# Hybrid decoder layer on eight cores: norm sums in two banks, an early log table, earlier last sums and later panel waits

**Profiler page.** How to read it: one execution, slowest core, us unless ns; L and a number is a source line. 1 busy time by engine, 2 the same in 40 slices (tenths; PEclk the granted TensorE clock), 3 DMA queues, 4 the chain that set the end, 5 groups by cost and what they waited for, 6 DMA issues and landing times.

```text
span 1984.7 us, 30032 instructions; the slowest of 8 cores (1976.6 to 1984.7 us)
## 1 busy us (share of the span) xinstructions
PE 1861.2 (94%) x12348; PEld 1158.3 (58%) x12348; DVE 482.6 (24%) x996; ACT 295.2 (15%) x545; POOL 126.1 (6%) x188
## 2 busy tenths in 40 slices
PE   2469999999999999999899999999999999999996
PEld 1236665466666666665456666666666666666654
DVE  1323331052122211245401011220112320110336
ACT  4221011321111111113401100001000001001121
POOL 1110000000100001000000000000000000000000
PEclk9659999999999999999999999999999999999998
DMA  9998676384666666864056556434433444434605
GB/s 248 167 165 146 109 114 102 55 152 87 107 115 120 116 118 116 166 176 77 9 97 116 104 88 116 77 64 76 73 59 65 75 80 76 73 66 83 107 1 181
DMA packets 54406, 205.64 MB, mean 104 GB/s; under 512 B 3648, under 2 KB 6080, under 8 KB 53760
## 3 DMA queue, kind: packets, MB, share of 16 engines
q0 software_dynamic: 45824, 174.07, 51.6%
q1 hardware_dynamic: 8016, 28.73, 4.4%
q10 hardware_dynamic: 432, 0.91, 0.2%
HBM read 367.92 MB, written 9.84 MB: 190 GB/s over the span
## 4 chain that ended last, share of the span: by engine, by line
PE 90%; DMA 8%; DVE 1%; ACT 1%; issue 1%; POOL 0%; DVEq 0%; SPq 0%; ACTq 0%; POOLq 0%
PE PS L273 84%; DMA ring<-w_ada 3%; PE PS L400 3%; DMA MISC<-w_in 2%; DMA R<-xT 1%; PE PS L293 1%; DMA ring<-w_in 1%; PE PS L305 1%; DMA ring<-w_fi 0%; DVE R L1087 0%; PE PS L356 0%; PE PS L472 0%; PE PS L328 0%; PE PS L416 0%; DVE SCR L1030 0%
## 5 line engine op out<-in xcount | busy, mean ns | idle before, releaser
L273 PE MATMUL PS<-R,ring 128*128 128x363 bf16 (+2 forms) x10048 | 1573.6, 319 | 13.7 <-DMA ring<-w_fi 4.8
L273 PEld LDWEIGHTS PS<-R,ring 128*128 128x128 bf16 x10048 | 983.1, 98 | 587.7 <-issue 28.3
L1038 DVE TENSOR_TENSOR R<-PS,MISC 128x363 bf16<-128x363 f32 (+1 forms) x132 | 70.7, 536 | 576.8 <-PE PS L273 576.5
L731 ACT ACTIVATE MISC<-PS 128x363 f32<-128x363 f32 (+1 forms) x132 | 62.2, 472 | 668.7 <-PE PS L273 668.6
L960 DVE TENSOR_TENSOR R<-PS,R 128x363 f32<-128x363 f32 (+1 forms) x96 | 51.3, 534 | 288.2 <-PE PS L273 287.6
L273 PE MATMUL PS<-R 128*128 128x363 bf16 (+1 forms) x768 | 121.2, 318 | 0.0
L984 DVE SCALAR_TENSOR_TENSOR R<-PS,modT,R 128x363 f32<-128x363 f32 x128 | 76.2, 596 | 163.3 <-PE PS L273 162.1
L273 PEld LDWEIGHTS PS<-R 128*128 128x128 bf16 x768 | 75.1, 98 | 43.3
L678 ACT ACTIVATE R<-PS 128x363 f32<-128x363 f32 (+1 forms) x96 | 45.4, 473 | 307.7 <-PE PS L273 307.7
L1117 POOL DMA_DIRECT2D ring<-w_fi x44 | 31.4, 714 | 626.5 <-PE PS L273 515.9
L1117 POOL DMA_DIRECT2D ring<-w_ada x48 | 34.4, 718 | 541.5 <-PE PS L273 345.4
(11 more groups left out here) (105 smaller groups left out, 550.6 us busy)
## 6 DMA issues: line engine op xcount, KB each, us to landing
ring<-w_ada POOLq DMA_DIRECT2D x48, 1024.0 KB, 10.9
ring<-w_fi POOLq DMA_DIRECT2D x44, 1024.0 KB, 8.8
ring<-w_in POOLq DMA_DIRECT2D x35, 1024.0 KB, 11.1
R<-xT SPq DMA_DIRECT2D x4, 2180.0 KB, 24.4
R<-xT SPq DMA_DIRECT2D x8, 1088.0 KB, 38.8
ring<-w_pab POOLq DMA_DIRECT2D x16, 512.0 KB, 11.8
ring<-w_fo POOLq DMA_DIRECT2D x8, 1024.0 KB, 8.8
ring<-w_fm POOLq DMA_DIRECT2D x8, 768.0 KB, 7.0
```

What stands on the lines that cost most here:

```text
L273: ins = pe.matmul(PS[:, b, 0:n], lhsT=pan[:, k, i * 128:(i + 1) * 128], rhs=rhs[:, k, o0:o0 + n], start=k == 0, stop=k == nk - 1)
L731: act.activation(out=K.sg[:, j % 2, o0:o0 + n], in_=PS[:, K.bank_of[("gate", j, t)], 0:n], func=AF.Silu).then_inc(*K.evA.done(("gate", j, t)))
L1038: dve.tensor_tensor(out=K.actb[:, slot, o0:o0 + n], in0=PS[:, K.bank_of[("up", j, t)], 0:n], in1=K.sg[:, j % 2, o0:o0 + n], op=ALU.mult).t ...
```

**Old kernel.**

| | us |
|---|---|
| time, median of 3 runs (lowest to highest) | 2293.91 (1988.34 to 2309.01) |
| profiled execution, its own time | 1986.27 |
| its span, slowest core (all cores) | 1984.7 (1976.6 to 1984.7) |
| TensorE busy (matmuls) | 1861.2, 94% |
| VectorE, ScalarE, GpSimd busy | 482.6, 295.2, 126.1 |
| chain that ended last | TensorE 90%, DMA 8% |

**Task.**

```
h = _rms(x, g_mix) * (1 + sc_m) + sh_m            # mod = silu(c) @ w_ada + b_ada, split in six
b_gate, c_gate, hc, u, v, ga, gb = split(h @ w_in)
ya = b_gate * short_conv(c_gate * hc, w_conv)
yb = gelu(u) * (spatial_gate(_rms(gelu(v), g_v), w_sg) + b_sg)
merged = sigmoid(ga) * (ya @ w_pa) + sigmoid(gb) * (yb @ w_pb)
x = x + gt_m * (merged @ w_out)
h2 = _rms(x, g_ffn) * (1 + sc_f) + sh_f
gate, up = split(h2 @ w_ffn_in)
x = x + gt_f * ((silu(gate) * up) @ w_ffn_out)
y = _rms(x, g_final)
```

**Modification.**

- The two sums over partitions of parts 1 and 2 go to bank 7 and bank 6, both right behind the second unit of part 0, and ScalarE's log and exp come one block earlier; `h2_at` spreads the scaling over 14 blocks instead of 13.
- A one-element log on ScalarE ahead of part 0 (`log_table`).
- The sums of the squares of the last two blocks come behind one feed-forward unit instead of behind two and four; the scaled part 0 goes through four buffers (`tx4`) instead of two.
- TensorE waits for an up panel behind the gate units.
- The ticks of seven modulation panels lie at conv panels 2, 3, 5, 6, 7, 8, 9 instead of 2, 4, 5, 7, 8, 10, 11.
- TensorE waits for `cpa` and the modulation's input behind the first norm's sums instead of ahead of them.

```diff
@@ -154,6 +154,7 @@
 
         self.sqf = V(SCR, 0, F32, [2, 726])
         self.tx = V(SCR, 0, F32, [2, 726])
+        self.tx4 = V(SCR, 0, F32, [4, 363])
         self.acc = V(MISC, 0, F32, [726])
         self.accb = V(MISC, 2904, BF16, [726])
         self.sqb = V(MISC, 4356, BF16, [4, 364])
@@ -213,7 +214,7 @@
             ada[0] += n
 
     for i in range(1, 12):
-        add("w_in", i, 1 if i in (2, 4, 5, 7, 8, 10, 11) else 0)
+        add("w_in", i, 1 if i in (2, 3, 5, 6, 7, 8, 9) else 0)
     for i in range(12, 16):
         add("w_in", i, 1 if i == 15 else 0)
     for i in range(16, 20):
@@ -313,11 +314,16 @@
             ada_rows(p)
             pend.append(lambda p=p: ada_columns(p))
 
-    def channel_sum(name, sig, src):
-        for s, nm in reader7:
-            pe.wait_ge(*s.after(nm))
-        pe.matmul(PS[:, 7, 0:src.ap[1][1]], lhsT=K.onesbf[:], rhs=src, start=True, stop=True).then_inc(*K.full.done(name))
-        reader7[:] = [(sig, name)]
+    def channel_sums(name):
+
+        pe.wait_ge(*K.dved.after(name + ("accb",)))
+        for t, bank, last in ((1, 7, reader7), (2, 6, reader6)):
+            for s, nm in last:
+                pe.wait_ge(*s.after(nm))
+            n = TT[t][1]
+            pe.matmul(PS[:, bank, 0:n], lhsT=K.onesbf[:], rhs=K.accb[:, 363 * (t - 1):363 * (t - 1) + n], start=True,
+                      stop=True).then_inc(*K.full.done(name + ("rms", t)))
+            last[:] = [(K.actd, name + ("rms", t))]
 
     def square_sum(name, m):
 
@@ -330,8 +336,6 @@
 
 
     pe.wait_ge(*K.const.after("ones"))
-    pe.wait_ge(*K.p["p_a"].after("a"))
-    pe.wait_ge(*K.actd.after("csil"))
     for k in range(KC):
         pe.wait_ge(*K.actd.after(("sq", k)))
         for t in range(3):
@@ -358,6 +362,8 @@
             if k == KC - 1:
                 ins.then_inc(*K.full.done(name))
 
+    pe.wait_ge(*K.p["p_a"].after("a"))
+    pe.wait_ge(*K.actd.after("csil"))
     for p in range(16):
         ada_rows(p)
         ada_columns(p)
@@ -477,10 +483,8 @@
     pe.wait_ge(*K.dved.after(("merged", 15, 0)))
     for m in range(KC):
         unit(("out", m, 0), K.evD, wout[m // 2], m % 2, K.merged, KC, 0, 363)
-        if m in (1, 2):
-            if m == 1:
-                pe.wait_ge(*K.dved.after(("out", "accb")))
-            channel_sum(("out", "rms", m), K.actd, K.accb[:, 363 * (m - 1):363 * (m - 1) + TT[m][1]])
+        if m == 1:
+            channel_sums(("out",))
         if m >= 2:
             square_sum(("out",), m - 2)
 
@@ -488,13 +492,15 @@
     for b, (j0, j1) in enumerate(FFN_BLOCKS):
         for j in range(j0, j1, 2):
             n, pg = next_panel("w_fi", j)
-            n2, pu = next_panel("w_fi", j + 1)
             if j == 0:
                 pe.wait_ge(*K.actd.after(("h2", 15)))
                 pe.wait_ge(*K.dved.after(("h2", 15)))
-                for i in range(2):
-                    group(("gate", i), K.evA, pg, i, K.h2T, KC, TT, (1, 2))
-                    square_sum(("out",), KC - 2 + i)
+                group(("gate", 0), K.evA, pg, 0, K.h2T, KC, TT, (1,))
+                square_sum(("out",), KC - 2)
+                square_sum(("out",), KC - 1)
+                group(("gate", 0), K.evA, pg, 0, K.h2T, KC, TT, (2,))
+                group(("gate", 1), K.evA, pg, 1, K.h2T, KC, TT, (1, 2))
+                n2, pu = next_panel("w_fi", j + 1)
                 for i in range(2):
                     group(("up", i), K.evD, pu, i, K.h2T, KC, TT, (1, 2))
                 pe.wait_ge(*K.actd.after(("h2", 15, 0)))
@@ -541,10 +548,8 @@
             unit(("fo", 2, m, t), K.evD, wfl[m // 2], m % 2, K.actb, KC, TT[t][0], TT[t][1])
     for m in range(KC):
         unit(("fo", 2, m, 0), K.evD, wfl[m // 2], m % 2, K.actb, KC, 0, 363)
-        if m in (1, 2):
-            if m == 1:
-                pe.wait_ge(*K.dved.after(("fo", 2, "accb")))
-            channel_sum(("fo", 2, "rms", m), K.actd, K.accb[:, 363 * (m - 1):363 * (m - 1) + TT[m][1]])
+        if m == 1:
+            channel_sums(("fo", 2))
         if m >= 2:
             square_sum(("fo", 2), m - 2)
     square_sum(("fo", 2), KC - 2)
@@ -696,14 +701,19 @@
             act.wait_ge(*K.full.after(name + ("sum", m - 4)))
         act.activation(out=K.sqb[:, m % 4, 0:363], in_=K.x1[:, m, 0:363], func=AF.Square).then_inc(*K.actd.done(name + ("sq", m, 0)))
 
+    def log_table():
+
+        act.activation(out=K.vsd[0:1, 15:16], in_=K.onesbf[0:1, 0:1], func=AF.Ln)
+
     def rstd(name):
 
         for t in (1, 2):
             o0, n = TT[t]
             act.wait_ge(*K.full.after(name + ("rms", t)))
-            act.activation(out=K.rstdB[:, o0:o0 + n], in_=PS[:, 7, 0:n], func=AF.Ln, bias=EPS, scale=1.0 / D).then_inc(
+            act.activation(out=K.rstdB[:, o0:o0 + n], in_=PS[:, 8 - t, 0:n], func=AF.Ln, bias=EPS, scale=1.0 / D).then_inc(
                 *K.actd.done(name + ("rms", t)))
         act.wait_ge(*K.actd.after(name + ("rms", 2)))
+        act.wait_ge(*K.actd.after(name + ("rms", 1)))
         act.activation(out=K.rstdB[:, 363:T], in_=K.rstdB[:, 363:T], func=AF.Exp, scale=-0.5).then_inc(*K.actd.done(name + ("rstd",)))
 
     def rstd_last(name):
@@ -720,7 +730,7 @@
 
     def h2_last(k):
         act.wait_ge(*K.dved.after(("tx", k, 0)))
-        act.activation(out=K.h2T[:, k, 0:363], in_=K.tx[:, k % 2, 0:363], func=AF.Identity, bias=K.modT[:, 48 + k, 0:1],
+        act.activation(out=K.h2T[:, k, 0:363], in_=K.tx4[:, k % 4, :], func=AF.Identity, bias=K.modT[:, 48 + k, 0:1],
                        scale=K.modT[:, 64 + k, 0:1]).then_inc(*K.actd.done(("h2", k, 0)))
 
     def silu(j, t):
@@ -734,16 +744,16 @@
     act.wait_ge(*K.modv.after(39))
     for m in range(KC):
         square(("out",), m)
-    for m in range(KC):
+    log_table()
+    for m in range(KC):
+        if m == 1:
+            rstd(("out",))
         square_last(("out",), m)
-        if m == 2:
-            rstd(("out",))
         for k in h2_at(m):
             h2_prompt(k)
     rstd_last(("out",))
     for k in range(8):
         h2_last(k)
-    act.wait_ge(*K.full.after(("out", "sum", KC - 1)))
     for t in (1, 2):
         silu(0, t)
     for k in range(8, KC):
@@ -764,16 +774,17 @@
 
     for m in range(KC):
         square(("fo", 2), m)
-    for m in range(KC):
+    log_table()
+    for m in range(KC):
+        if m == 1:
+            rstd(("fo", 2))
         square_last(("fo", 2), m)
-        if m == 2:
-            rstd(("fo", 2))
     rstd_last(("fo", 2))
 
 
 def h2_at(m):
 
-    return range((m - 3) * 16 // 13, (m - 2) * 16 // 13) if m >= 3 else ()
+    return range((m - 2) * 16 // 14, (m - 1) * 16 // 14) if m >= 2 else ()
 
 
 def vector_program(dve, K):
@@ -1022,12 +1033,11 @@
     def scaled_last(k):
         if k == 0:
             dve.wait_ge(*K.actd.after(("out", "rstd", 0)))
-        if k < 2:
-            dve.wait_ge(*K.actd.after(("h2", 14 + k)))
-            dve.wait_ge(*K.dved.after(("h2", 14 + k)))
-        else:
-            dve.wait_ge(*K.actd.after(("h2", k - 2, 0)))
-        dve.tensor_tensor(out=K.tx[:, k % 2, 0:363], in0=K.x1[:, k, 0:363], in1=K.rstdB[:, 0:363], op=ALU.mult).then_inc(
+            dve.wait_ge(*K.actd.after(("h2", 15)))
+            dve.wait_ge(*K.dved.after(("h2", 15)))
+        if k >= 4:
+            dve.wait_ge(*K.actd.after(("h2", k - 4, 0)))
+        dve.tensor_tensor(out=K.tx4[:, k % 4, :], in0=K.x1[:, k, 0:363], in1=K.rstdB[:, 0:363], op=ALU.mult).then_inc(
             *K.dved.done(("tx", k, 0)))
 
     def up(j, t):
```

**Outcome.** New time over old: 0.9863, so faster.

The changed kernel takes 1960.23 us, median of 4 runs (1959.86 to 1960.44); the kernel before takes 1988.34 and 1986.30 us. The ratio is 0.9863, 95% interval 0.9840 to 0.9887: 27 us, 1.4%, less.

What follows compares the result with a forecast made beforehand. TensorE, busy 94% of the span, was taken as the bound, so only its standstills and slow matmuls behind them could be won: 9.8, 6.4, 7.6 and 4.2 us, 28 us off 1988.3, giving 1960 us, range 1949 to 1973 us.

Steps and rivals of the forecast that it cites:

- the last stores stay: End of the kernel: the last sixteen products and stores were to stay as they were, with no gain counted.
- Norms: Both norms: two waits, 6.5 us, go with two banks and early log table, plus 1.7 us slow matmuls each: 9.8 us.
- First feed-forward panels: Last sums after one unit, not four: the 4.6 us silu wait and 1.8 us of slow matmuls go: 6.4 us.
- Second pair of panels: Up panel lands in the shadow of six gate units: 4.8 us wait and 2.8 us slow matmuls go: 7.6 us.
- The v stage: Its panels load two panels earlier: 2.8 us wait and an estimated 1.4 us of slow matmuls go: 4.2 us.
- The feared slowing: Five modulation panels in a row might make five conv panels late: 38 us lost against 28 won, 1998 us.
- Releasing the first sums from the load of the constants (`cpa`): First 150 us: waits for x and modulation panels remain, so this release was to move nothing.

**Why the prediction was right in its total, and which steps failed.**

The forecast was 1960 us, 28 us less, all of it from places where TensorE stood still; the kernel takes 1960.2 us, 27 us less. The main cause is shown: five waits of TensorE are gone (one in each of two norms, one for a silu, one for an up panel, one for the v panels), and with them the slow matmuls behind them. Two steps failed all the same. The forecast laid the wait in the norms on the shared bank and the late log table; what held it was the place of ScalarE's log behind a square, and moving that alone gave 10 us. And it said that the last stores stay; on the slowest core they took 3.1 us longer. Of a mean core's time between the start and the last sum 26.6 us went, and putting the parts back one at a time brought back 5.6 us (ScalarE's order in the norms), 5.4 (the last sums), 7.0 (the wait for the up panel) and 3.0 (the modulation panels); the first is less than its term below, because with the second bank and the early table the wait that came back was 2.17 us instead of 3.23, and matmuls were slow behind 5 of its 16 waits on the eight cores, against 13 of 16 before.

- **Norms, forecast 9.8 us.** Measured 4.6 + 5.2 = 9.8 us, by TensorE's time from the norm's first sum to the first gate unit, or to the last sum in the last norm. The size was right, the mechanism was not, and the agreement in size is luck: the change takes the wait away whatever held it. The forecast took the shared bank and the late log table as what held the second sum. It was ScalarE's order: the log stood in its stream behind the third square, which needs the third unit's output, so TensorE, which had run that unit, stood still until VectorE and ScalarE had worked it off. With the order alone changed in the kernel before, one bank and a late table, these two times came to 41.4 and 38.5 us, the changed kernel's, where the kernel before has 46.0 and 43.7, and the time fell by 10 us (ratio 0.9950). With two banks and an early table but the old order the wait was back, 2.17 us in each norm. The forecast's 1.7 us of slow matmuls behind each wait is not the same on all cores either: in the second norm of the kernel before three of eight cores ran on at full clock behind the same 3.23 us, in the last norm none did. Without the early table nothing was lost (ratio 0.9864 against 0.9863). The profile before had shown it: the first sum began at 912.30 us and lasted 0.3, the table load began at 916.40, the moment the third square ended.

ScalarE and TensorE at the norm, timeline of the kernel before:

```profile
912.30 0.32 PE L319 MATMUL PS<-MISC,onesbf 128*128 128x363 bf16 x1
...
915.88 0.51 ACT L697 ACTIVATE MISC<-R 128x363 bf16<-128x363 f32 x1 [2.11 <-DVE R L984]
916.40 1.28 ACT L704 ACT_TABLE_LOAD   x1
917.70 0.47 ACT L704 ACTIVATE rstdB<-PS 128x363 f32<-128x363 f32 x1
...
918.32 0.31 PE L319 MATMUL PS<-MISC,onesbf 128*128 128x362 bf16 x1 [3.23 <-ACT rstdB L704]
```

The same stretch of the kernel after:

```profile
905.30 0.51 ACT L702 ACTIVATE MISC<-R 128x363 bf16<-128x363 f32 x1 [0.17 <-DVE R L995]
...
906.46 0.47 PE L324 MATMUL PS<-MISC,onesbf 128*128 128x363 bf16 x2
906.77 2.63 PE L274 MATMUL PS<-R,ring 128*128 128x363 bf16 x16
...
906.88 0.84 ACT L713 ACTIVATE rstdB<-PS 128x363 f32<-128x363 f32 x2 [1.07 <-PE PS L324]
...
909.24 0.32 PE L334 MATMUL PS<-MISC,onesbf 128*128 128x363 bf16 x1
```

The logs now follow the sums by 0.4 us instead of 5.4. A releaser named "ACT rstdB" tells which instruction came last, not why it came late; that is read from the line above it on its own engine. The Trainium skill ("TensorE: Matmul & The Clock Gate", section "Architectural detail: the array is 16× 32×32, not 1× 128×128") says that ScalarE's queue is strict first in, first out; the trace agrees, with a log whose input lay ready 3.8 us before its table load began.

- **First feed-forward panels, forecast 6.4 us.** Measured 6.5, by the way that was forecast: the last columns' log came 7.5 us earlier (12.4 us behind the first gate unit before, 4.9 after, means of the cores), and the wait for the silu went. The earlier sums carry 5.4 us of it: with the last two sums put back alone the wait for the silu returned with 3.8 us. The rest fits the scaled part 0 going through four buffers instead of two, which was not run alone.
- **Second pair of panels, forecast 7.6 us.** Measured 4.7 + 2.5 = 7.2; with the up panel waited for early again, and nothing else, the time rose by 7.0 us and that one wait was back.
- **The v stage, forecast 4.2 us.** This term was read from one core, with a wait of 2.8 us and 1.4 us of slow matmuls that were an estimate without a row. The cores waited 0.7 to 4.5 us before, and none waits after. Up to the norm's first sum the mean core gained 3.2 us, 0.9 of them behind the v stage's start; the slowest core of each execution came there 5.8 us sooner. With the modulation panels put back alone the waits were 1.1 to 3.7 us.
- **"The last stores stay": wrong.** From the last sum to the end of the span the slowest cores took 14.9 us before and take 18.0 now. No edit stands behind the last sum. Before, waits that differ from core to core, those for the v panels first, had spread the cores, 4.5 to 8.4 us within each pair (0 and 1, 2 and 3, ...); of cores 6 and 7, 8.4 us apart, one stored at 331 to 336 GB/s while the other still computed. Now the pairs come to the last sum within 1.2 us of each other, and the same two cores store at the same time, at 288 to 296 GB/s each from 1942 to 1946 us and at 222 to 234 in the 8 us behind that. With the modulation panels put back alone, three pairs were 2.9 to 3.9 us apart again and their later cores had tails of 15.4 to 15.6 us; the fourth, 0.7 us apart, kept 17.3 and 17.6. Over 32 pairs of eight kernels the later core's tail falls by 0.58 us for each us by which its partner came earlier. On the slowest core the last sum came 29.2 us sooner (1969.8 to 1940.6 us), and 3.1 us of them went back into the tail. The Trainium skill ("HBM Reference", opening and section "Specifications (TRN2)") says that two cores share one memory and its bandwidth; the correlation agrees for just these pairs, though the 222 to 234 GB/s of these stores are well under the 358 GB/s that the page gives as each one's share. That the memory is what slows them is not shown.
- **The feared slowing did not come.** Five modulation panels in a row did not make a conv panel late on any core: no wait for a conv panel stands in the waits of the kernel after.
- **Releasing the first sums from the load of the constants (`cpa`) moved nothing**, as forecast. On the slowest cores TensorE now begins its sums at 17.7 us instead of 22.9, but it then waits for x and the modulation panels, and the units behind that stretch start at 151.6 us instead of 152.2. On one chip they started at 148.3 us with the release (the changed kernel without the early table) and at 148.2 without it (the kernel before with ScalarE's order alone), means of the cores.

So the total agreed partly by luck: three terms were right in size, one of them for the wrong reason, and on the slowest cores the v stage gave 5.8 us where 4.2 were forecast, while the tail, forecast to stay, took 3.1 back.

**What to carry to other kernels.**

Where the busiest engine waits for a small chain on another, read what stands ahead of that chain in the other engine's own stream before giving it a second buffer: one moved call gave all 10 us, the second bank and the early table none. A wait for a panel belongs at the first use, behind all work that does not need it. And on eight cores a wait that differs from core to core also staggers their last stores, so taking it away gives part of the gain back at the end; count the term over all cores, not on one.

**What the runs showed of the hardware that was not expected.**

- Behind the same standstill of TensorE the granted clock fell on some cores and not on others. With the old order put back every core stood still for 2.17 us in both norms: behind it the clock was lower on three cores in the second norm and on two in the last, and 1.00 on the others. On core 1 it was 0.63 in the mean, between the lower level and full, from 909.9 to 914.0 us and a unit took 4.12 us in the timeline; on core 0 it took 2.63, as ahead of the wait. A standstill of 0.74 us (v stage, core 1 of the kernel before) left it at 1.00.

TensorE's clock on core 1 in the run with log and exp behind the third square, by stretch (the figure ahead of the DMA share, third from the end):

```profile
907.60:909.86 2.26, 0.09 (x1) 0.03 (x1) 0.59 (x1) 1.23 (x3) 0.00 (x0) 1.00 0.97 179
909.86:914.00 4.14, 4.14 (x18) 2.25 (x19) 0.00 (x0) 0.81 (x1) 0.00 (x0) 0.63 0.75 139
914.00:918.00 4.00, 4.00 (x26) 2.48 (x25) 2.37 (x4) 1.66 (x3) 0.71 (x1) 0.95 0.11 13
```

The same place on core 0 of that run, in TensorE's timeline:

```profile
910.25 0.31 PE L334 MATMUL PS<-MISC,onesbf 128*128 128x363 bf16 x1 [2.17 <-ACT rstdB L713]
910.41 2.63 PE L274 MATMUL PS<-R,ring 128*128 128x363 bf16 x16
```

The clock is still 1.00 in the standstill itself and falls after it, so the price, where there is one (1.7 us between these two cores' stretches, 45.4 and 43.7 us), lies in the next unit, where it looks like slow matmuls. A price read on one core is therefore not that of all.

- A table load on ScalarE stood behind the wait of the activation that needs it: in the kernel without the early log it began at 904.76 us, 0.4 us after the start of the sums that the log waits for, although ScalarE had been idle for 1.05 us. It took 1.28 us, and the log followed at once.
- TensorE's stretches without waits for transfers repeat to 0.03 us between cores, chips and kernels (41.41 to 41.44 and 38.52 to 38.53 us on all cores of six kernels), so they tell kernels apart that the times, with intervals of 3 to 5 us to each side, leave open.
